# Splitting the branch weights and mixer rows under the projection, the gates' sigmoid at evacuation, and GpSimd's queue for the recurrence's rows

## What was changed

Four things are done.

1. The 24 branch weights are loaded, split and stored as `brh_d` and `brl_d` in DRAM during projection slots 12 to 83, one every three slots. ACT issues these transfers: a load (256 KB) and two stores (256 KB each) for each m. `branch_inputs` then loads both halves (2 x 256 KB) straight into `br_h` and `br_l`.
2. y_a is split in slots 44 to 50 and y_c at its evacuation, half a head at a time; both are stored as high and low rows, and `y_rows(0)` and `y_rows(1)` load 2 x 2 MB. Only y_b is still split after loading.
3. The gates go through Sigmoid at their evacuation (slots 108 to 155), and `gates_made` is gone.
4. y_b's stores and the z loads move from SP's queue to POOL's. SP's order becomes: branch 0, y_rows(0), branches 1 and 2, the router's constants, branches 3 to 5, y_rows(1). From m = 10 a load of `wo_raw` waits until ACT has copied block m - 10.

The diff, cut:

```diff
+SPLIT_SLOT, SPLIT_EVERY, YA_SLOT = 12, 3, 44
@@ SP @@
             def y_rows(br):
-                sp.dma_start(y_raw[br % 2][:], ys[...]).then_inc(s_yl, 16)
+                if br < 2:
+                    for dst, src in ((y_h[br], ysh), (y_l[br], ysl)):
+                        sp.dma_start(dst[:].bitcast(F32), src[br].rearrange(...)).then_inc(s_yl, 16)
+                else:
+                    sp.dma_start(y_raw[:], ys.rearrange(...)).then_inc(s_yl, 16)
...
-                sp.dma_start(br_raw[:, u], w_br[BRANCHES[m // NB], m % NB]).then_inc(s_br[u], 16)
+                for dst, src in ((br_h, brh_d), (br_l, brl_d)):
+                    sp.dma_start(dst[:, u].rearrange(...).bitcast(F32), src[m]).then_inc(s_br[u], 16)
...
+            sp.wait_ge(s_o, 3)
+            branch_inputs(0)
+            sp.wait_ge(s_o, 4)
             y_rows(0)
-            sp.wait_ge(s_o, 3)
-            for m in range(3):
-                branch_inputs(m)
+            branch_inputs(1)
+            branch_inputs(2)
...
-            for t in range(NT):
-                if t == NT - 4:
-                    branch_inputs(3)
-                    branch_inputs(4)
-                sp.wait_ge(s_yb, t + 1)
-                sp.dma_start(ys[NC:2 * NC, ...], y_t[:, t % 2]).then_inc(s_ydma[t % 2], 16)
-                if t + 2 < NT:
-                    z_tile(t + 2)
+            branch_inputs(3)
+            branch_inputs(4)
             branch_inputs(5)
             sp.wait_ge(s_o, NT)
             y_rows(1)
...
+                    if m >= 10:
+                        sp.wait_ge(s_woh, m - 9)
@@ POOL @@
-            pool.wait_ge(s_ay, 2 * NH)
-            pool.dma_start(ys[0:NC, :]..., a_u[:]).then_inc(s_yast, 16)
+            pool.wait_ge(s_yal, NH)
+            for dst, src in ((ysh, ya_h), (ysl, ya_l)):
+                pool.dma_start(dst[0]..., src[:].bitcast(F32)).then_inc(s_yast, 16)
...
+            def head_stored(h, r):
+                pool.wait_ge(s_ycl, 2 * h + r + 1)
+                for dst, src in ((ysh, c_yh), (ysl, c_yl)):
+                    pool.dma_start(dst[1, h * HD:(h + 1) * HD, r * HALF:(r + 1) * HALF], ...).then_inc(s_ycst, 16)
...
             pool.sem_inc(s_clr, 1)
+            z_tile(0)
+            z_tile(1)
+            for t in range(NT):
+                pool.wait_ge(s_yb, t + 1)
+                pool.dma_start(ys[...], y_t[:, t % 2]).then_inc(s_ydma[t % 2], 16)
+                if t + 2 < NT:
+                    z_tile(t + 2)
@@ ACT @@
-                    if CH_Z <= c < CH_GATE:
-                        nc.scalar.activation(o, bank, ACT.Silu).then_inc(s_ev, 1)
+                    if c >= CH_Z:
+                        nc.scalar.activation(o, bank, ACT.Silu if c < CH_GATE else ACT.Sigmoid).then_inc(s_ev, 1)
...
+            def raw_branch(m):
+                if m >= 2:
+                    act.wait_ge(s_wbs[m % 2], 32 * (m // 2))
+                else:
+                    act.wait_ge(s_dz, 16 * NT)
+                act.dma_start(bw_raw[:, m % 2], w_br[...]).then_inc(s_wbr[m % 2], 16)
+            def branch_split(m):
+                act.wait_ge(s_wbr[m % 2], 16 * (m // 2 + 1))
+                nc.scalar.copy(bw_h[:, m % 2], bw_raw[:, m % 2]).then_inc(s_wbh, 1)
+            def branch_stored(m):
+                act.wait_ge(s_wbl, m + 1)
+                for dst, src in ((brh_d, bw_h), (brl_d, bw_l)):
+                    act.dma_start(dst[m], src[:, m % 2].bitcast(F32)).then_inc(s_wbs[m % 2], 16)
...
+                m, step3 = (n - SPLIT_SLOT) // SPLIT_EVERY, (n - SPLIT_SLOT) % SPLIT_EVERY
+                if 0 <= m < 3 * KD:
+                    if step3 == 0:
+                        branch_split(m)
+                    elif step3 == 1:
+                        branch_stored(m)
+                    elif m + 2 < 3 * KD:
+                        raw_branch(m + 2)
...
-                if t == 6:
-                    gates_made(0)
-                    gates_made(1)
...
-                if t in (4, 5):
-                    for k in range(2 * (t - 4), 2 * (t - 4) + 2):
-                        y_high(0, k)
-                if t == 5:
-                    branch_high(0)
-                    branch_high(1)
-                if t == 5:
-                    branch_high(2)
@@ DVE @@
+            def branch_low(m):
+                dve.wait_ge(s_wbh, m + 1)
+                nv.tensor_tensor(bw_l[:, m % 2], bw_raw[:, m % 2], bw_h[:, m % 2].bitcast(F32), ALU.subtract).then_inc(s_wbl, 1)
+            def rows_low_turned(h, r):
+                dve.wait_ge(s_yo, 2 * h + r + 1)
+                nv.tensor_tensor(c_yl[:], ps[7], c_yh[:].bitcast(F32), ALU.subtract).then_inc(s_ycl, 1)
@@ PE @@
-                        pe.wait_ge(s_yl2, NH * (br + 1))
-                    pe.wait_ge(s_bl, m + 1)
+                        pe.wait_ge(*((s_yl, 32 * (br + 1)) if br < 2 else (s_yl2, NH)))
+                    pe.wait_ge(s_br[u], 32 * (m // 3 + 1))
```

More of the change, by code:

```diff
@@ L313, in build @@
         s_xst = sem("block_inverses_stored")
+        s_wbr = [sem(f"branch_raw_loaded{u}") for u in range(2)]
+        s_wbh = sem("branch_weights_high")
+        s_wbl = sem("branch_weights_low")
+        s_wbs = [sem(f"branch_weights_stored{u}") for u in range(2)]
+        s_yah = sem("y_a_high")
+        s_yal = sem("y_a_low")
+        s_ycl = sem("attention_low")
         front = [*s_xin, s_grow, s_ss0, s_ms0, s_rt0, s_rs0, s_xn, s_xt, s_hh, s_hl, s_wraw, s_wh, s_wl, s_grp, s_ev, *s_st,
@@ L492, in build, with sem @@
         assert rx2.at <= TEMP_AT + 4 * (6 * NH * P + 3 * T + 2 * HALF)
+        again = [h.num for h in front]
+        for h in front:
+            nc.release_semaphore(h)
+        def sem(name):
+            return nc.alloc_semaphore(name=name, num=again.pop(0)) if again else nc.alloc_semaphore(name=name)
         s_yl = sem("y_loaded")
@@ L929, in rows_loaded @@
                     pool.wait_ge(s_xst, 16 * NH)
+                    for u in range(2):
+                        pool.wait_ge(s_wbs[u], 32 * (3 * KD // 2))
                 for u in range(3):
@@ L940, in _ @@
             pool.wait_ge(s_frd, 16)
-            pool.wait_ge(s_yast, 16)
+            pool.wait_ge(s_yast, 32)
             pool.wait_ge(s_bss, NQ)
@@ L988, in _ @@
                             keys_queries(h + 1, 0)
-                    if t == 4 and h:
-                        head_stored(h - 1)
+                    if t in (3, 4) and h:
+                        head_stored(h - 1, t - 3)
             rows_stored(8 * NH - 2)
@@ L993, in _ @@
             rows_loaded(NH - 1)
-            head_stored(NH - 1)
-            pool.wait_ge(s_ycst, 16 * NH)
+            head_stored(NH - 1, 0)
+            head_stored(NH - 1, 1)
+            pool.wait_ge(s_ycst, 64 * NH)
             pool.wait_ge(s_rwd, 16)
@@ L1308, in o_exps, with y_high @@
                     nc.scalar.activation(o_y[:, n % 4], o_y[:, n % 4], ACT.Exp, scale=-0.5).then_inc(s_ol, 1)
-            def y_high(br, k):
-                act.wait_ge(s_yl, 16 * (br + 1))
-                nc.scalar.copy(y_h[br % 2][:, k], y_raw[br % 2][:, k]).then_inc(s_yh, 1)
-            def branch_high(m):
-                act.wait_ge(s_br[m % 3], 16 * (m // 3 + 1))
-                nc.scalar.copy(br_h[:, m % 3], br_raw[:, m % 3]).then_inc(s_bh, 1)
-            def gates_made(m):
-                act.wait_ge(s_gr[m % 3], 16 * (m // 3 + 1))
-                nc.scalar.activation(gate[:, m % 3], gate[:, m % 3], ACT.Sigmoid).then_inc(s_sg, 1)
+            def y_high(k):
+                act.wait_ge(s_yl, 16 * 5)
+                nc.scalar.copy(y_h[0][:, k], y_raw[:, k]).then_inc(s_yh, 1)
             def wo_high(k):
-                act.wait_ge(s_wor, 16 * (k + 1))
+                act.wait_ge(s_wor[k % 4], 16 * (k // 4 + 1))
                 nc.scalar.copy(wo_h[:, k], wo_raw[:, k]).then_inc(s_woh, 1)
@@ L1793, in _ @@
                         level6_masked(t)
+                if 8 <= j and phase == 1 and j % 8 in (3, 4):
+                    rows_low_turned(j // 8 - 1, j % 8 - 3)
+                m = (n - SPLIT_SLOT) // SPLIT_EVERY
+                if 0 <= m < 3 * KD and (n - SPLIT_SLOT) % SPLIT_EVERY == 0:
+                    branch_low(m)
+                if YA_SLOT <= n < YA_SLOT + 2 * NH and (n - YA_SLOT) % 2 == 0:
+                    y_a_low((n - YA_SLOT) // 2)
             def values(t):
@@ L2407, in turn_rows @@
                 if h + r:
[L2408 removed]
+                    pe.wait_ge(s_ycl, 2 * h + r)
                 for a in range(4):
```

113 lines of the change are left out of this document (51 added, 62 removed).

## The computation

```python
h = rmsnorm(x, norm_mix_g)
proj = h @ w_in                       # 9736 columns: A u,v | B q,k,v,z,beta,alpha | C q,k,v | 3 x 1024 gates
y_a = spatial_gating_mixer(a_u, a_v, ...)          # (1024, 512)
y_b = gated_deltanet_mixer(b_q, b_k, b_v, b_z, ...)# recurrence over the tokens, rmsnorm, * silu(z)
y_c = dilated_attention_mixer(c_q, c_k, c_v, rel_bias)
gates = sigmoid(gates.reshape(B, T, 3, D))
merged = gates[0]*(y_a @ w_branch[0]) + gates[1]*(y_b @ w_branch[1]) + gates[2]*(y_c @ w_branch[2])
x = x + merged @ w_out
x = x + hierarchical_moe(rmsnorm(x, norm_ffn_g), ...)   # top-1 of 4 groups, top-2 of 8 experts
return rmsnorm(x, final_norm_g)
```

## The kernel as it stood

| | us |
|---|---|
| median of 3 runs | 1989.96 |
| lowest, highest | 1989.85, 1990.46 |
| the profiled execution | 1989.03 |
| its span | 1987.3 |

### Its profile

One profiled execution on the slowest core, in us unless ns is written; L12 is line 12 of the kernel. 1 busy time (PEld: TensorE's weight loads), 2 busy tenths in 40 slices (PEclk: granted clock), 3 DMA queues, 4 the chain that ended last, 5 costly groups with the idle time before them and its releaser, 6 DMA issues.

```text
span 1987.3 us, 26235 instructions
## 1 busy us (share of the span) xinstructions
PE 1923.4 (97%) x9734; PEld 1612.4 (81%) x9734; DVE 1089.6 (55%) x1339; ACT 937.5 (47%) x1294; POOL 299.5 (15%) x454
## 2 busy tenths in 40 slices
PE   7999999999999999999998899999999999999994
PEld 6998888888888888888897687886888888888871
DVE  5113744243432323231257586349888888898875
ACT  5223334222334433332157443124777877778752
POOL 1000000002132222311000000001222223222220
PEclk9999999999999999999999999988999999999997
DMA  6212124687345453524573754246999999999956
GB/s 228 86 43 70 70 82 152 238 304 264 104 162 162 158 176 132 172 108 137 166 259 92 286 154 148 85 157 242 390 379 385 390 390 387 389 386 378 375 215 258
DMA packets 160578, 435.04 MB, mean 219 GB/s; under 512 B 25760, under 2 KB 63600, under 8 KB 154605
## 3 DMA queue, kind: packets, MB, share of 16 engines
q1 hardware_dynamic: 134716, 367.30, 50.4%
q0 software_dynamic: 25776, 66.56, 9.9%
HBM read 361.74 MB, written 88.83 MB: 227 GB/s over the span
## 4 chain that ended last, share of the span: by engine, by line
PE 90%; DVE 3%; DMA 2%; ACT 2%; issue 1%; SPq 0%; POOL 0%; POOLq 0%; ACTq 0%; DVEq 0%
PE psum L647 25%; PE psum L649 25%; PE psum L648 25%; PE psum L2335 2%; PE psum L2311 2%; PE psum L2679 1%; DMA gate<-pt_scratch 1%; PE psum L2321 1%; PE psum L2348 1%; PE psum L2701 1%; PE psum L2603 1%; PE psum L2281 1%; PE psum L2739 1%; PE psum L2740 1%; DMA wraw<-in_w_first 0%
## 5 line engine op out<-in xcount | busy, mean ns | idle before, releaser
L2085 DVE TENSOR_TENSOR e_l<-e_raw,e_h 128x2048 fp32r<-128x2048 f32 x190 | 423.8, 2285 | 33.5 <-ACT e_h L1406 33.4
L647 PE MATMUL psum<-hT_h,w_l 128*128 128x512 f32 x1088 | 432.9, 398 | 0.0
L649 PE MATMUL psum<-hT_h,w_h 128*128 128x512 f32 x1088 | 424.4, 390 | 0.0
L648 PE MATMUL psum<-hT_l,w_h 128*128 128x512 f32 x1088 | 423.8, 389 | 0.0
L1406 ACT CAST e_h<-e_raw 128x2048 fp32r<-128x2048 f32 x190 | 351.9, 1928 | 12.5 <-PE psum L649 9.4
L649 PEld LDWEIGHTS psum<-hT_h,w_h 128*128 128x128 f32 x1088 | 204.2, 188 | 43.8
L648 PEld LDWEIGHTS psum<-hT_l,w_h 128*128 128x128 f32 x1088 | 204.7, 188 | 39.7
L647 PEld LDWEIGHTS psum<-hT_h,w_l 128*128 128x128 f32 x1088 | 204.5, 188 | 39.3
L1532 DVE TENSOR_TENSOR w_l<-wraw,w_h 128x2048 fp32r<-128x2048 f32 (+1 forms) x38 | 87.0, 2290 | 246.5 <-ACT w_h L1091 246.5
L647 PE MATMUL psum<-e_h,xT_l 128*128 128x512 f32 x512 | 203.4, 397 | 0.7 <-DVE xT_l L2091 0.7
L649 PE MATMUL psum<-e_h,xT_h 128*128 128x512 f32 x512 | 200.7, 392 | 0.0
(11 more groups left out here) (396 smaller groups left out, 3127.5 us busy)
## 6 DMA issues: line engine op xcount, KB each, us to landing
e_raw<-in_w_e SPq DMA_DIRECT2D x192, 1024.0 KB, 7.9
wraw<-in_w_in_t SPq DMA_DIRECT2D x37, 1024.0 KB, 4.9
pt_scratch<-stage SPq DMA_DIRECT2D x52, 512.0 KB, 3.7
gate<-pt_scratch SPq DMA_DIRECT2D x24, 512.0 KB, 3.8
e_rows<-rows_scratch SPq DMA_DIRECT2D x8, 1280.0 KB, 9.1
h_scratch<-xn SPq DMA_DIRECT2D x16, 512.0 KB, 3.6
yg<-expert_rows SPq DMA_DIRECT2D x16, 512.0 KB, 9.8
c_all<-attention_scratch POOLq DMA_DIRECT2D x4, 1560.0 KB, 8.4
```

What stands on the lines that cost most here:

```text
L647: nc.tensor.matmul(out_ap, ll, rh, start=first, stop=False)
L648: nc.tensor.matmul(out_ap, lh, rl, start=False, stop=False)
L649: return nc.tensor.matmul(out_ap, lh, rh, start=False, stop=last)
L2085: nv.tensor_tensor(e_l[:, c], e_raw[:, c], e_h[:, c].bitcast(F32), ALU.subtract).then_inc(s_el13 if c < 4 else s_el2, 1)
```

## Timing with the edit

The kernel needs nearly the same time, 0.22% less.

The change makes the kernel faster by about 0.2%. Its median is 1986.09 us (1982.67 to 2168.77, 14 runs) against 1989.99 us in the runs of before beside it; the ratio is 0.9978, 95% interval 0.9970 to 0.9985. The forecast was 1981.7, so 4.4 us of the expected 8.3 did not come. The profiled execution took 1986.65 us with a span of 1984.9, 2.4 us under that of before. (The one time above 2100 us, at a mean granted clock of 0.84 against 0.98 to 0.99 in the others, is left out of the ratio.)

A forecast was written before the change was run, and what follows sets the result against it. PE, 90% of the chain, was taken as the bound. Recurrence -4.4, branch products -7.8 and slots 62 to 78 +3.9 sum to -8.3 us: profiled 1989.03 becomes 1980.7, median 1981.7; range 1977 to 1991.

The forecast's parts named there:

- The recurrence: Recurrence stage: PE's waits behind ACT's copy Pm and before the first branch weight go, y_rows(0) stays hidden; 4.4 us won.
- The waits that should go: Branch products, half 4 to output product: gaps, start and slow pace before branch weights, 10.3 us lost, nearly all to be had.
- The wait that stays at m = 6: Branch products: from T (half 4's start) SP resumes at T + 20.6 behind y_b's stores; PE stalls 2.5 us.
- Later loads fit: Branch products after m = 6: 1.5 MB per m is 267 GB/s; y_rows(2)'s 2 MB have 11.2 us.
- Rival 2: Branch products, m = 6: y_b's stores land late behind 4 MB, clock halves; 7.4 instead of 2.5 us, 1986.6; chance 0.14.
- 2.5 should keep it: Branch products, m = 6: a PE stall of 2.5 us should leave the granted clock at 1.00.
- Slots 62 to 78: 369 to 477 us: ACT's work ahead of w_high and later e_rows in slot 62 cost PE 3.9 us, bounds 1 and 14.
- slot 71's wait for the stores: Slot 71: ACT waits for slot 70's two stores, then issues, ahead of w_high; 0.6 + 0.4 = 1.0 us lost.
- rival 3: Before 477 us: ACT's issues are dear or its stores late; 10 us instead of 3.9, total 1987.8; chance 0.12.
- The 1.0 us for slot 62: Slot 62: SP's loads issued 0.5 us later share DMA engines with 0.5 MB of stores; 1.0 us lost.
- Slots 12 to 60, Sigmoid, y_c's halves: Added splits, some 35 table loads (45 us on ACT) and extra DVE steps are covered in these stretches; each costs nothing.
- POOL's queue: Moved stores and z loads: 0.5 us per issue, priced within T + 20.6 (T: half 4's start); by the page up to 2.5 more.

## Looking back

### Why the prediction was right or wrong, step by step

**The recurrence: right.** Forecast 4.4 us, measured 5.30; 4.7 are the three gaps, the other 0.6 is not traced. All kernels of the change that were run have 84.49 to 84.55 us there. The gaps at 1049.4 and 1062.3 went, and the 4 MB of y_rows(0) were hidden.

**The waits that should go: right.** The 4.77 us at m = 5 are gone, and so are two small ones, 0.31 at m = 8 and 0.49 at m = 20. The 1.59 us at 1116.36 stood before m = 6, where the new wait is. (The prediction's 4.9 for the gap at 1106.5 is 4.77 in the row.) The base of 124.2 us for 44 halves was measured as 123.92, so before lost 10.6 us, where the forecast said 10.3.

**The wait that stays at m = 6: this step failed.** Its term is the landing of y_b's stores, 3.3 us "by the 512 KB of the earlier trace rows", with "Later loads fit" behind it. It measured 8.1 us, so SP went on at T + 25.6 instead of T + 20.6 (0.7 of these 5.0 us are POOL's two issues, the rest the landing), and PE waited 7.7 us instead of 2.5. In place of that step the runs show a queue of bytes. y_rows(1) had become 4 MB and was issued 8 us ahead of the stores; I had asked of y_rows(0) whether its 4 MB were hidden and never of y_rows(1), and the row of 3.3 us came from a stretch with the DMA engines half idle. With the 4 MB elsewhere (2.9 us, T + 20.7, a wait of 3.2) or with 2 MB (T + 20.8, 2.95) the rest of the step's arithmetic holds. Rival 2, at a chance of 0.14, named this way, but at 7.4 us in all; it cost 7.7 of idle and 3.1 of pace. That its 1986.6 us lies within 0.5 of the measured median is luck: the other two stages gave 1.7 us more than forecast and this one 3.4 less than the rival had it.

**The clock: wrong.** "2.5 should keep it" rested on one gap of 3.21 us that had. In the kernel with y_c unsplit a gap of 2.95 us was followed by 1.8 us of lost pace.

**Slots 62 to 78: near in its sum by luck, not right in all its parts.** Forecast 2.9 us in the slots, measured 2.5. The copies cost their 1.0; slot 67's issues cost 1.5 instead of 0.9; slot 71's wait for the stores cost nothing instead of 1.0. So the near sum comes from 0.6 too little in one place and 1.0 too much in another. Issues of over 1 us on ACT, the sign given for rival 3, show at slots 67 and 70 (1.48 and 1.22 us); only the first stood before a w_high that PE needed. The 1.0 us for slot 62 was not there: no wait of PE shows it. The step of DVE that this product needs ended 1.0 us ahead of it before (379.83 and 380.83) and 0.56 ahead after (380.83 and 381.39). The product stands 0.56 us later than before, but over the kernels run here that start lies between 379.1 and 381.4 us, whatever their code at this point. With the 2.5 this 0.56 makes the 3.08 of the table.

**Slots 12 to 60, Sigmoid, y_c's halves: right, nothing.** 307.00 of 307 us busy, and 210.00 of 210 from 480 to 690 us.

**POOL's queue: small, as said.** An issue of y_b's rows took 0.75 us on POOL against the 0.5 assumed. The Trainium skill ("SBUF — State Buffer", A bandwidth-pool intuition that's wrong) has a transfer that takes some 0.62 us alone take some 3.1 us beside a `tensor_copy` of VectorE. None of the eight stores and eight loads here took over 0.76; but the operations of DVE beside them are tensor_tensor, scalar_tensor_tensor and a transpose, none of them a copy, so no run here shows that price, and the prediction's 2.5 us by the page had no copy to come from.

**The number.** 5.30 less 0.17 less 3.08 is 2.05 us at the output product, and 2.4 at the end of the span. The medians say 3.9; the runs of the change spread over 6 us (1982.67 to 1988.62), those of before over 3, so a single pair of profiles does not fix the difference to better than 2 us.

### What to carry to other kernels

When a value is split ahead of time and stored as two halves, its load doubles: ask of every load that grows what is issued behind it in the next ten microseconds, on any queue, and take the landing time from a stretch that is just as full. A wait of the issuing engine and bytes in front are two causes with one symptom; issuing 15 us earlier took only 3.4 of 7.7 us off a transfer that stood behind 4 MB, while fewer bytes in front of it (rows in parts, rows of half the size, w_out later) took the rest. Background work cost nothing here in the stretches where PE never idled, and up to its full price in the one where its helpers are just in time, so choose its slots by that and not by an even spacing.

### What the runs showed of the hardware that was not expected

**A gap of about 3 us may or may not cost clock.** The same gap of 3.21 us at tile 6 is followed by full clock in the kernel before and by a lower one in the kernel with Sigmoid alone, where 0.59 and 0.55 over 2 us each are 1.7 us of pace lost. The two windows, of before and of that kernel:

```profile
1062.00:1064.00 2.00, 1.71 (x7) 1.43 (x8) 2.00 (x7) 0.00 (x0) 0.00 (x0) 1.00 0.00 0
```

```profile
1062.00:1064.00 2.00, 2.00 (x8) 1.53 (x7) 1.97 (x6) 0.00 (x0) 0.00 (x0) 0.59 0.00 0
1064.00:1066.00 2.00, 2.00 (x7) 1.58 (x6) 1.90 (x4) 0.00 (x0) 0.00 (x0) 0.55 0.00 0
```

Its recurrence is 1.6 us longer than before for it (91.40 against 89.83). In the branch products, idle time and what was lost beyond it (the stage less 123.92 less the idle) were 2.95 and 1.8, 4.3 and 1.6, 7.7 and 3.1, and 3.16 with 7.77 and 4.3 together; gaps of 3.1 and 1.5 us cost only 0.5 in one kernel, and one of 2.7 cost 2.0 in another. The shortest gap with the lower level right behind it is one of 2.36 us, ahead of m = 6 in the kernel with Sigmoid alone:

```profile
1118.00:1120.00 2.00, 2.00 (x6) 1.61 (x5) 2.00 (x4) 1.36 (x2) 0.00 (x0) 0.50 0.94 356
```

What decides at 3 us stays open.

**Issues grow long when the engines are full.** Behind the 4 MB in the kernel with y_rows(1) last, single issues on SP took up to 2.47 us (br_l at 1106.14), where they take 0.43 otherwise.

**An issue on ACT runs beside a copy that stands ahead of it, and holds one that stands behind it.** In the kernel with ACT's split work behind w_high, the second issue of slot 67 took 1.38 us from 412.16 on and w_high ran from 412.20; in the changed kernel w_high waited 1.36 us behind the like.
